# Window gathers and combines of a pair step moved into two places, and three more buffers for weight units

## The edit

`FILLS_IN` and the gathers by threes go away. Each pair's window is gathered singly, in four fills of 128-column matmuls. Windows live in the two halves of `xT` alone. In `back(j)` the fills of window j + 2 and the combines stand after chunk 1 and after chunk 3: two fills and two combines in each place; the fills of window 1 and of the gates stand together after front 0. Combines of chunks 1 and 2 use the banks `pp[0:2]`. The part of `proj` that held windows becomes two more places for weight units, and `kvup` a third, all three used by expert units only. Expert units go round 11 places, the others round the 8 of the ring in the order 2, 3, ... 7, 0, 1.

```diff
+def places():
+    turn = [(2 + i) % RING for i in range(RING)]
+    later = list(range(RING, PLACES)) + turn
+    home = [turn[u % RING] for u in range(MOE)] + [later[i % PLACES] for i in range(LAYER_UNITS - MOE)]
+    ends = {p: max(u for u in range(LAYER_UNITS) if home[u] == p) for p in range(PLACES)}
+    before, nth, seen = [], [], {}
+    for u, p in enumerate(home):
+        last = seen.get(p, (ends[p] - LAYER_UNITS, 0))
+        before.append(last[0])
+        nth.append(last[1] + 1)
+        seen[p] = (u, last[1] + 1)
+    return home, before, nth, [seen[p][1] for p in range(PLACES)]
...
+PER_WINDOW = 4
+GATE_FILLS = (2 * PER_WINDOW, 3 * PER_WINDOW)
+X_FILLS = (PAIR_COUNT + 1) * PER_WINDOW
+def first_fill(j):
+    return j * PER_WINDOW if j < 2 else (j + 1) * PER_WINDOW
...
         comb_bank = [pp[2], pp[3]]
+        comb_banks = [comb_bank, pp[0:2], pp[0:2], comb_bank]
...
+        def place(u):
+            p = HOME[u]
+            if p < RING:
+                return ring[:, p, :]
+            if p < RING + 2:
+                return proj[:, (2 + p - RING) * D_MODEL:(3 + p - RING) * D_MODEL]
+            return kvup[:, :, :].rearrange("p r n -> p (r n)")[:, 0:D_MODEL]
...
         def window(j):
-            s = j % 4
-            return xg[s // 2][:, :, s % 2 * WIN:(s % 2 + 1) * WIN]
+            return xT[:, :, j % 2 * WIN:(j % 2 + 1) * WIN]
...
-                def unit(src, dst, base, g):
-                    if g % RING == 0:
-                        wait_apart(sp, slots_free, base + g + 1)
+                def unit(src, u, n=KU * NW):
+                    if HOME[u] >= RING and NTH[u] == 1:
+                        sp.wait_ge(slots_free, freed(l, IN_UNITS + RYT_UNITS))
+                    elif u % RING == 0:
+                        wait_apart(sp, slots_free, freed(l, BEFORE[u]))
                     else:
-                        sp.wait_ge(slots_free, base + g + 1)
-                    sp.dma_start(dst, src).then_inc(unit_in[g % RING], 16)
+                        sp.wait_ge(slots_free, freed(l, BEFORE[u]))
+                    sp.dma_start(place(u)[:, 0:n], src.rearrange("a p n -> (a p) n")).then_inc(unit_in[HOME[u]], 16)
...
                 def fill(n):
-                    j, pairs, f = gather_of(n)
-                    cols = pairs * WIN
-                    per = 4 if pairs == 1 else 1
...
-                    for i in range(per):
-                        k = f * per + i
+                    for i in range(4):
+                        k = f * 4 + i
                         for t in range(TILES):
-                            last = mm(x[:, i * cols:(i + 1) * cols], xs[:, t, k * P:(k + 1) * P],
-                                      hot[:, t, j * WIN:j * WIN + cols], start=(t == 0), stop=(t == TILES - 1))
+                            last = mm(x[:, i * WIN:(i + 1) * WIN], xs[:, t, k * P:(k + 1) * P],
+                                      hot[:, t, j * WIN:(j + 1) * WIN], start=(t == 0), stop=(t == TILES - 1))
...
                 def front(j):
...
+                        if j >= 2:
+                            wait_added(j - 2, 2, t)
...
-                                if kk % 2 == 1:
-                                    fill_in("front", j, h)
-                                    h += 1
...
                 def combine(j, c):
...
+                    if c == 1:
+                        pe.wait_ge(h_ready, l * PAIR_COUNT + min(j + 2, PAIR_COUNT))
                     for t in range(TILES):
-                        if n:
-                            pe.wait_ge(acc_added, l * (PAIR_COUNT * WO_CHUNKS * TILES) + n * TILES - 1 + t)
-                        mm(comb_bank[t][:, :], gT[:, j, t * P:(t + 1) * P], yb[:, c * NW:(c + 1) * NW],
+                        if c >= 2:
+                            wait_added(j, 3 - c, t)
+                        elif c == 0 and j:
+                            wait_added(j - 1, 3, t)
+                        mm(comb_banks[c][t][:, :], gT[:, j, t * P:(t + 1) * P], yb[:, c * NW:(c + 1) * NW],
                            start=True, stop=True).then_inc(comb_filled, 1)
...
                 def back(j):
...
-                            if kk % 2 == 1:
-                                fill_in("back", j, 2 * c + kk // 2)
-                        if c:
+                        if c % 2 == 1:
+                            for f in (c - 1, c):
+                                if j + 2 < PAIR_COUNT:
+                                    fill(first_fill(j + 2) + f)
                             combine(j, c - 1)
-                    combine(j, WO_CHUNKS - 1)
-                for n in range(4):
+                            combine(j, c)
+                for n in range(PER_WINDOW):
                     fill(n)
                 front(0)
+                for n in range(PER_WINDOW, GATE_FILLS[1]):
+                    fill(n)
```

More of the change, by code:

```diff
@@ L83 @@
 UNIT_AT, LAYER_UNITS = unit_places()
[L84 to L103, removed]
+EXTRA = 3
+RYT_UNITS = 4
+PLACES = RING + EXTRA
+def places():
[10 more added lines that the diff above has]
+    return home, before, nth, [seen[p][1] for p in range(PLACES)]
+HOME, BEFORE, NTH, USES = places()
+CREDIT = 1 - min(BEFORE)
+PER_WINDOW = 4
[3 more added lines that the diff above has]
+    return j * PER_WINDOW if j < 2 else (j + 1) * PER_WINDOW
 TRI = 3 * P
@@ L186, in plan @@
             steps += more
-    steps += [("sbo", h) for h in range(4)] + [("wo", u) for u in range(4)] + [("ryT", 0), ("ryT", 1)]
-    steps += [("wo", u) for u in range(4, WO_UNITS)]
+    steps += [("sbo", h) for h in range(4)] + [("wo", u) for u in range(RYT_UNITS)] + [("ryT", 0), ("ryT", 1)]
+    steps += [("wo", u) for u in range(RYT_UNITS, WO_UNITS)]
     return steps
@@ L278, in trunk @@
         ln_g, ln_b = proj[:, 0:D_MODEL], proj[:, D_MODEL:2 * D_MODEL]
-        xg = [xT[:, :, :], proj[:, 2 * D_MODEL:4 * D_MODEL].rearrange("p (k s) -> p k s", k=KT)]
         hot = proj[:, 4 * D_MODEL:5 * D_MODEL].rearrange("p (t s) -> p t s", t=TILES)
@@ L312, in trunk @@
         lnp_first = sem("lnp_first")
-        unit_in = [sem(f"unit_in{i}") for i in range(RING)]
+        unit_in = [sem(f"unit_in{i}") for i in range(PLACES)]
         slots_free = sem("slots_free")
@@ L369, in freed, with wait_unit @@
         def freed(l, unit):
-            return l * LAYER_UNITS + (RING + unit + 1)
+            return l * LAYER_UNITS + (CREDIT + unit + 1)
+        def wait_unit(eng, l, u):
+            eng.wait_ge(unit_in[HOME[u]], l * (16 * USES[HOME[u]]) + 16 * NTH[u])
         def wait_drained(eng, l, *steps):
@@ L416, in trunk, with w_slice, over_w_slice @@
         comb_bank = [pp[2], pp[3]]
+        comb_banks = [comb_bank, pp[0:2], pp[0:2], comb_bank]
         turn_bank = pb[0]
         y_bank = [pb[1], pb[2]]
-        def w_slice(slot, kk, n=NW):
-            return ring[:, slot, kk * n:(kk + 1) * n]
+        def place(u):
[5 more added lines that the diff above has]
+            return kvup[:, :, :].rearrange("p r n -> p (r n)")[:, 0:D_MODEL]
+        def w_slice(u, kk, n=NW):
+            return place(u)[:, kk * n:(kk + 1) * n]
+        def over_w_slice(i, kk):
+            return ring[:, i, kk * NW:(kk + 1) * NW]
         def window(j):
-            s = j % 4
-            return xg[s // 2][:, :, s % 2 * WIN:(s % 2 + 1) * WIN]
+            return xT[:, :, j % 2 * WIN:(j % 2 + 1) * WIN]
         def x_bank(n):
-            return pb[0] if n in (1, 3) else pb[3]
+            return pb[(3, 0)[n % 2]]
         def wait_copied(eng, l, n):
@@ L466, in _ @@
                         src = w_in[bass.ds(l * IN_UNITS + g, 1), :, 0:KU * width(n)]
-                        unit(src.rearrange("a p n -> (a p) n"), ring[:, g % RING, 0:KU * width(n)],
-                             l * LAYER_UNITS, g)
+                        unit(src, g, KU * width(n))
                         g += 1
@@ L471, in _ @@
                     src = w_o[bass.ds(l * WO_UNITS + i, 1), :, :]
-                    unit(src.rearrange("a p n -> (a p) n"), ring[:, g % RING, :], l * LAYER_UNITS, g)
+                    unit(src, g)
                     g += 1
@@ L481, in load_front @@
                                 src = w[bass.ds((l * N_EXPERTS + e) * CHUNK_UNITS + q, 1), :, :]
-                                unit(src.rearrange("a p n -> (a p) n"), ring[:, u % RING, :], l * LAYER_UNITS, u)
+                                unit(src, u)
                                 u += 1
@@ L504, in _ @@
                 with sp.If(most > CAP):
-                    wait_apart(sp, slots_free, (l + 1) * LAYER_UNITS + RING)
+                    wait_apart(sp, slots_free, (l + 1) * LAYER_UNITS + CREDIT)
                     with sp.Fori(0, N_EXPERTS) as e:
@@ L701, in copy_fill @@
                         return
[L702 to L716, removed]
-                def front(j):
[L720 to L724, removed]
+                    f = n % PER_WINDOW
+                    j = n // PER_WINDOW - (n >= GATE_FILLS[1])
```

(87 more changed lines are left out.)

2 lines of the change are left out of this document (removed).

## The program it belongs to

```python
def grouped_moe(x, w_router, w_gate, w_up, w_down):
    ...                                   # router: gates (b, s, 16), two of them not zero
    hg = jnp.einsum('bsd,edf->bsef', x, w_gate)
    hu = jnp.einsum('bsd,edf->bsef', x, w_up)
    act = jax.nn.silu(hg) * hu * gates[..., None].astype(x.dtype)
    return jnp.einsum('bsef,efd->bsd', act, w_down)

for l in range(DEPTH):                    # DEPTH = 2
    proj = jnp.einsum('bsd,dn->bsn', x, w_in[l])
    ...                                   # three groups of attention heads
    mix = jnp.einsum('bsm,md->bsd', jnp.concatenate([y_sb, y_ret, y_dsa], axis=-1), w_o[l])
    x = layer_norm(DEEPNORM_ALPHA * x + mix, ln1_g[l], ln1_b[l])
    ffn = grouped_moe(x, w_router, w_gate[l], w_up[l], w_down[l])
    x = layer_norm(DEEPNORM_ALPHA * x + ffn, ln2_g[l], ln2_b[l])
```

## Baseline

| what | value |
|---|---|
| median of three runs (lowest, highest) | 2155.18 us (2154.76, 2155.69) |
| the profiled execution's own time, its span | 2154.64 us, 2152.6 us |
| granted TensorE clock, mean | 0.976 |
| TensorE matmuls busy | 1983.9 us (92%) |
| VectorE, ScalarE, GpSimd busy | 456.2, 290.5, 34.3 us |
| bytes moved by DMA | 555.07 MB, mean 258 GB/s |
| gather matmul of 128 columns, shortest recorded duration | 274 ns |

### One profiled run, no edit

The page is one execution under the profiler, slowest core; times in us unless marked ns, Lnnn a source line. Parts: engine busy times, 40 slices in busy tenths (PEclk is TensorE's granted clock), DMA queues, the critical chain, the costliest instruction groups (busy, mean ns, idle before and its releaser), DMA issues.

```text
span 2152.6 us, 20051 instructions
## 1 busy us (share of the span) xinstructions
PE 1983.9 (92%) x7228; PEld 897.0 (42%) x7229; DVE 456.2 (21%) x890; ACT 290.5 (13%) x621; POOL 34.3 (2%) x40
## 2 busy tenths in 40 slices
PE   7999999998899989888899999999969998998885
PEld 3545554444533333322254555544445332333221
DVE  2131100312501111111321311003152011111115
ACT  2111330101011011000121114201011100110001
POOL 0000002000000000000000000020000000000000
PEclk9999999999799999999999999999979999999998
DMA  8433333353498999999944333334436899999994
GB/s 340 171 127 123 132 109 129 114 198 117 191 394 326 421 421 397 377 421 421 391 168 144 130 117 118 137 117 160 154 118 277 351 369 421 409 363 423 421 421 176
DMA packets 78028, 555.07 MB, mean 258 GB/s; under 512 B 9536, under 2 KB 9920, under 8 KB 11488
## 3 DMA queue, kind: packets, MB, share of 16 engines
q1 hardware_dynamic: 74304, 538.08, 63.3%
q10 hardware_dynamic: 3136, 11.97, 1.5%
q0 software_dynamic: 480, 3.61, 0.4%
HBM read 551.53 MB, written 2.10 MB: 257 GB/s over the span
## 4 chain that ended last, share of the span: by engine, by line
issue 64%; PE 25%; DMA 7%; DVE 2%; POOL 2%; ACT 0%; SPq 0%; ACTq 0%; POOLq 0%; DVEq 0%
PE pp L1034 7%; PE pp L820 5%; PE pb L1072 5%; DMA ring<-in_w_down 4%; PE pb L1002 3%; PE pp L1059 3%; DMA ring<-in_w_up 2%; PE pp L806 2%; DMA proj<-in_in_b 1%; POOL yT L560 0%; POOL proj L564 0%; POOL yT L561 0%; POOL yT L562 0%; DVE xs L1543 0%; DVE xs L1541 0%
## 5 line engine op out<-in xcount | busy, mean ns | idle before, releaser
L806 PE MATMUL pp<-ring,xT 128*128 128x512 f32 (+1 forms) x1536 | 655.8, 583 | 7.6 <-DMA ring<-in_w_in 7.0
L806 PEld LDWEIGHTS pp<-ring,xT 128*128 128x128 f32 x1536 | 289.3, 191 | 327.6 <-issue 307.6
L1034 PE MATMUL pp<-ring,proj 128*64 128x512 f32 x1024 | 229.2, 596 | 39.9 <-DMA ring<-in_w_up 37.0
L1072 PE MATMUL pb<-ring,ra 128*64 128x512 f32 x1024 | 235.8, 602 | 26.3 <-DMA ring<-in_w_down 24.5
L1034 PE MATMUL pp<-ring,xT 128*64 128x512 f32 x1024 | 233.4, 598 | 5.3 <-DMA ring<-in_w_up 4.4
L820 PE MATMUL pp<-ring,yT 128*128 128x512 f32 x512 | 223.7, 599 | 9.3 <-ACT yT L665 6.7
L1473 DVE TENSOR_TENSOR yT<-yT,pp 128x512 f32<-128x512 f32 x128 | 87.8, 688 | 326.4 <-PE pp L1059 326.4
L1034 PEld LDWEIGHTS pp<-ring,proj 128*64 128x64 f32 x1024 | 76.9, 137 | 186.5 <-issue 186.5
L820 PEld LDWEIGHTS pp<-ring,yT 128*128 128x128 f32 x512 | 98.2, 192 | 132.3 <-issue 129.2
L1072 PEld LDWEIGHTS pb<-ring,ra 128*64 128x64 f32 x1024 | 72.8, 137 | 179.3 <-issue 179.3
L1002 PE MATMUL pb<-proj,xs 128*128 128x128 f32 (+1 forms) x512 | 135.1, 407 | 2.3 <-DVE proj L1416 2.3
(11 more groups left out here) (224 smaller groups left out, 982.1 us busy)
## 6 DMA issues: line engine op xcount, KB each, us to landing
ring<-in_w_gate SPq DMA_DIRECT2D x128, 1024.0 KB, 11.4
ring<-in_w_up SPq DMA_DIRECT2D x128, 1024.0 KB, 9.6
ring<-in_w_down SPq DMA_DIRECT2D x128, 1024.0 KB, 13.6
ring<-in_w_in SPq DMA_DIRECT2D x88, 1024.0 KB, 4.8
ring<-in_w_o SPq DMA_DIRECT2D x32, 1024.0 KB, 4.8
ring<-in_w_in SPq DMA_DIRECT2D x8, 656.0 KB, 18.6
kvup<-in_w_kv_up ACTq DMA_DIRECT2D x2, 1536.0 KB, 6.2
xs<-in_x SPq DMA_DIRECT2D x2, 1024.0 KB, 8.4
```

Source lines behind the costliest of these rows:

```text
L806: last = mm(pp[2 * (c % 2) + t][:, 0:w], xT[:, k, t * P:(t + 1) * P], w_slice(slot, kk, w), start=(k == 0), stop=(k == KT - 1))
L1034: last = mm(bank[rows, :], x[:, k, rows], w_slice((u + side) % RING, kk), start=(k == 0), stop=(k == KT - 1))
L1072: last = mm(y_bank[c % 2][rows, :], hT[:, kk * P + side * SIDE:kk * P + (side + 1) * SIDE], w_slice((u + side) % RING, kk), start=(kk == 0 ...
```

## Timing with the edit

New time over old: 0.9703, so faster.

| what | before | after |
|---|---|---|
| median of the runs compared | 2155.43 us (4 runs, 2154.76 to 2156.79) | 2091.94 us (4 runs, 2090.46 to 2092.79) |
| ratio, 95% interval | | 0.9703, 0.9691 to 0.9716 |
| span of the profiled execution | 2152.6 us | 2089.8 us |
| granted TensorE clock, mean | 0.976 | 0.975 |
| TensorE matmuls busy | 1983.9 us | 1952.0 us |

The change takes 63.5 us off, 3.0%. The bytes are the same. These are two lines of the page after, the span in 40 slices: the share of the DMA engines, and the GB/s.

What follows compares the result with a forecast made beforehand. Weight transfers were taken to bound the expert stages, with TensorE just under them. 2155.2 - 61.7 (transfers that no longer fall back, and the lead) + 8 given back is about 2102 us, range 2088 to 2122.

Steps and rivals of the forecast that it cites:

- The limit and its price: Expert stages: weight transfers stay the limit at 421 GB/s; the change takes 61.7 us off the kernel.
- fallen-back transfers: Expert stages: transfers that no longer fall back from 421 GB/s return 15.6 and 8.9 us in layer one, 22.2 in two.
- 15 us of lead: Three units loaded before each expert stage begins take 7.5 us off the stream, twice 15 us.
- The 8 us given back: Added to the forecast time for a ring close to full after a back and later prefetch of the next layer's first units.
- TensorE's step: Expert stage: a pair step of 24 units takes TensorE some 57 to 59 us, just under the transfers' 59.8.
- A window's gathers: Gathering each pair by itself: 64 narrow instructions at 0.11 us each, 7.0 us per window, 42 us for six.
- The slower side: Narrow gathers don't overlap, cost 0.274 us each, 105 us per layer; TensorE bounds every step, 2189 us; slower 0.03.
- the spread alone: Expert stage: fills spread one window per step, with 11 ring places, stop the transfers falling back; no separate share for places.
- I had expected 2112: For the changed kernel with 8 places: 15 us of lead lost and some 5 us where the ring fills, 2105 to 2122.

## Afterwards

### Why the prediction was right, and which step was not

The forecast was 2102 us, 2088 to 2122; measured were 2091.9 us against 2155.4 before. The main cause of the gain: in the expert stage the weight stream sets the time, and with 11 places for units instead of 8, beside even steps, it runs at 421 GB/s without a stop. Before, it fell to 339 and 374 GB/s in two stretches of the first layer and to 350 and 381 in two of the second (1700 to 1780 and 1880 to 1960 us). With everything else changed but only 8 places the kernel took 2148.2 us, so 56.3 of the 63.5 us come only with the three more places. The first stage's last combine ends 32.4 us earlier.

- **The limit and its price held.** The stream should return 46.7 us of fallen-back transfers and 15 us of lead, 61.7 in all; 63.5 came. Taking the lead away alone, with the 11 places kept, cost 14.1 us. Halving the bytes of a third of the units, TensorE's work unchanged, took another 43.4 us off, so the stream is indeed what limits. By layer, in the profiled executions: the first was forecast to return 15.6 + 8.9 + 7.5 = 32.0 us, and its last combine ended 32.4 us earlier; the second was forecast to return 22.2 + 7.5 = 29.7 us, and from the start of its first projection on, which came 30.8 us earlier, the kernel took 62.8 - 30.8 = 32.0 us less. Part of that lies ahead of the stretch that the forecast was read from: from 1690 to 1700 us the stream before was already down to 345 GB/s.
- **The 8 us given back weren't needed.** I took them off for a nearly full ring and for the later prefetch of the next layer. The stream was at 420 to 422 GB/s in every slice wholly in the stage, and the gap to the next layer's projection grew by only 1.7 us, none of it a wait for a weight. This is the term that was mis-sized: 8 us against about 2.
- **TensorE's step held.** I estimated some 57 to 59 us against 59.8 of the stream; TensorE waited 1.4 + 1.3 us in the step read after the change, so it works some 57. A window's gathers took 7.4 us where I had 7.0. The slower side, gathers that don't overlap, didn't happen: they went at 3.68/32 = 0.115 us an instruction.
- **What I credited to the spread alone isn't the spread's.** The prediction counts 46.7 us for transfers that no longer fall back, without saying how much of it needs the places; only the 15 us of lead are theirs by name. That was its weak step, and that the sum came out near rests on both parts being in the change. With the fills spread and in two places but only 8 places, the kernel took 2148.2 us, 7.2 us less than before; I had expected 2112, because I took the spread for the cause of the 46.7. An even step still swings: TensorE uses 16 units in 28 us while 11 arrive, then spends up to 11 us (667.3 to 678.4) without freeing a place. I had counted the units in store, but not the pair held while it is used, nor those in flight that keep the stream full. With 8 places the ring was full and empty in turn, and the stream stopped 3.3 us in the step read. With 10 places it didn't stop, and the time was 2095.7 us.
- **Yet the depth alone isn't the cause either.** With 11 places and the same fills crowded into two steps the kernel took 2127.0 us, 35 us more. With the fills cut up between half-array matmuls it took 2106.7 us, 14.8 us more. Depth, even spread and the cheaper order each carry the result only beside the others, so their shares don't add: from before, spread and order 7 us; the depth on top 42 us (2148.2 to 2106.0); the lead 14 us. The old order of fills and combines with 11 places was not run, so what the depth would bring without the new order stays open; the crowded fills are the nearest to it.

The cheaper order is worth something because TensorE stands close behind the stream. One insertion of full-array matmuls between half-array ones cost 0.31 us beyond the two streams of work, in the kernel with fills interleaved: a period of 1.65 us, less 4 x 0.219 us of half-array instructions and 4 x 0.115 us of gathers. By itself the cheaper order bought little: TensorE's busy time in the first stage fell by 16.9 us, but with 8 places the whole kernel gained only 7.2. The Trainium skill, TensorEngine Tiling (Array Packing), Key Properties, says that a change of the tiling mode drains the engine; the trace agrees in kind, with 0.31 us for going there and back, though no run shows that the drain is what these 0.31 us are.

How many places a stream needs has to include what is in flight. A `w_in` unit of 1.05 MB, issued when little else was, landed a median of 4.8 us after its issue (section 6 of the page before and of the page after), against the 2.49 us in which the full stream moves one; so an estimate is that about two must be under way at all times. The Trainium skill, SBUF — State Buffer, The DMA setup-cost knee, has a fixed time of about 2 us per transfer beside its bytes; an estimate by it, with the 436 GB/s of the page's formula, is 2 + 1.05/0.436 = 4.4 us for a unit by itself, and the trace's 4.8 us is near it.

The decomposition rests on ratios with intervals of about 0.3% in width, 6 us; the 3.8 us between 10 and 11 places are too small to be priced by them.

### What to carry to other kernels

Size a ring by the swing within a step, not by its averages: the most units by which use runs ahead of the stream, plus what is held in use, plus what must be in flight. Here an estimate is 5.9 units (20 are used in 35 us, in which 14.1 arrive), plus 2, plus 2, so 9.9 places; 8 places stopped the stream and 10 did not, and since 9 were not run the rule is tested no closer than that. Then make the steps alike, because the swing decides how deep a ring is deep enough: here uneven steps cost 35 us with 11 places, and with even steps 8 places instead of 11 cost 56 us, 14 of them for the lead. Buffers that an earlier stage has left are worth most as such places, and each also starts the next stream one unit further on.

### What the runs showed of the hardware

- Narrow gathers in float32 (128 columns, a new set of weights for every matmul) went at 0.115 us an instruction in blocks of 32, though each is recorded with 0.275 us. Four instructions of 384 columns had taken 1.61 us interleaved, 1.30 without the 0.31 of the insertion (an estimate, as the 0.31 were measured with 128 columns), so 0.325 us each, 2.8 times as long for three times the columns: joining three pairs in one matmul had saved TensorE less than interleaving them cost.
- One insertion of four full-array instructions between half-array ones cost 0.31 us; with 16 places a step for them instead of two, in six steps of each layer, the kernel was 14.8 us slower.
- One core's stream held 421 GB/s for 449 us on end, from 573 to 1022 us, with TensorE busy 96% of that time (429.5 us) at a granted clock of 1.00.
